# Filler transposes before a kernel's FFN become 205 unread products in twenty forms

**Trace summary.** The page is one execution under the profiler, slowest core; times in us unless marked ns, Lnnn a source line. Parts: engine busy times, 40 slices in busy tenths (PEclk is TensorE's granted clock), DMA queues, the critical chain, the costliest instruction groups (busy, mean ns, idle before and its releaser), DMA issues. The chain is left out here.

```text
span 1828.5 us, 35122 instructions
## 1 busy us (share of the span) xinstructions
PE 1790.7 (98%) x13052; PEld 1671.4 (91%) x13052; DVE 1139.2 (62%) x1790; ACT 896.3 (49%) x1350; POOL 154.3 (8%) x189
## 2 busy tenths in 40 slices
PE   6999999999999999999999999999999999999998
PEld 5999998899999788999999779999999999988886
DVE  6665555656777766766565556666666666644445
ACT  6555454555544555454444445444554444433333
POOL 1001110000100101000000000100000000033321
PEclk9999999999999999999999999999999999999999
DMA  7555555565454455665564655666656666666554
GB/s 234 168 166 152 162 156 173 183 181 179 145 158 155 148 187 168 186 192 168 171 179 144 208 160 178 193 197 192 194 184 189 190 198 193 199 197 193 192 193 139
DMA packets 235612, 326.46 MB, mean 179 GB/s; under 512 B 12432, under 2 KB 170420, under 8 KB 234896
## 3 DMA queue, kind: packets, MB, share of 16 engines
q1 hardware_dynamic: 233440, 318.61, 56.5%
q0 software_dynamic: 1808, 6.69, 1.2%
q10 hardware_dynamic: 288, 0.11, 0.0%
HBM read 323.24 MB, written 2.13 MB: 178 GB/s over the span
## 5 line engine op out<-in xcount | busy, mean ns | idle before, releaser
L1662 DVE TENSOR_TENSOR w_low<-raw,w_high 128x1024 fp32r<-128x1024 f32 x603 | 736.1, 1230 | 573.0 <-ACT w_high L1163 571.4
L1163 ACT CAST w_high<-raw 128x1024 fp32r<-128x1024 f32 x603 | 626.9, 1049 | 645.3 <-PE bank L509 330.4
L507 PE MATMUL bank<-hT_high,w_high 128*128 128x256 f32 x2608 | 728.6, 279 | 6.1 <-DVE hT_low L1679 2.8
L509 PE MATMUL bank<-hT_high,w_low 128*128 128x256 f32 x2608 | 722.7, 277 | 0.0
L508 PE MATMUL bank<-hT_low,w_high 128*128 128x256 f32 x2608 | 722.7, 277 | 0.0
L507 PEld LDWEIGHTS bank<-hT_high,w_high 128*128 128x128 f32 x2608 | 490.8, 188 | 13.2 <-issue 5.8
L509 PEld LDWEIGHTS bank<-hT_high,w_low 128*128 128x128 f32 x2608 | 490.6, 188 | 0.0
L508 PEld LDWEIGHTS bank<-hT_low,w_high 128*128 128x128 f32 x2608 | 490.4, 188 | 0.1
L515 PE MATMUL bank<-w_high,yT_high 128*128 128x512 f32 x384 | 152.2, 396 | 4.8 <-POOL yT_low L2464 2.8
L517 PE MATMUL bank<-w_high,yT_low 128*128 128x512 f32 x384 | 149.8, 390 | 0.0
L516 PE MATMUL bank<-w_low,yT_high 128*128 128x512 f32 x384 | 149.8, 390 | 0.0
(11 more groups left out here) (322 smaller groups left out, 2166.7 us busy)
## 6 DMA issues: line engine op xcount, KB each, us to landing
raw<-in_w_up SPq DMA_DIRECT2D x176, 512.0 KB, 4.5
raw<-in_w_in SPq DMA_DIRECT2D x88, 512.0 KB, 3.7
raw<-in_w_down SPq DMA_DIRECT2D x88, 512.0 KB, 4.4
raw<-in_w_swa SPq DMA_DIRECT2D x72, 512.0 KB, 4.1
raw<-in_w_c SPq DMA_DIRECT2D x50, 512.0 KB, 3.8
raw<-in_w_mlao SPq DMA_DIRECT2D x32, 512.0 KB, 3.7
raw<-in_w_swao SPq DMA_DIRECT2D x32, 512.0 KB, 4.4
raw<-in_w_out SPq DMA_DIRECT2D x32, 512.0 KB, 4.0
```

The costliest lines, as they stand in the source:

```text
L507: nc.tensor.matmul(to, h, act_h[:, chunk, :], start=first, stop=False, skip_group_check=True)
L509: return nc.tensor.matmul(to, l, act_h[:, chunk, :], start=False, stop=last, skip_group_check=True)
L1163: nc.scalar.copy(whi(tile, i, n), raw[s][:, :]).then_inc(high_made, 1)
L1662: v.tensor_tensor(wlo(tile, i, n), raw[s][:, :], whi(tile, i, n).bitcast(F32), ALU.subtract).then_inc(low_made, 1)
```

**Timings so far.**

- time, median of 2 runs: 1831.53 us (1831.21 to 1831.85)
- span of the profiled execution: 1828.5 us
- TensorE matmul busy: 1790.7 us, 98%
- TensorE weight load busy: 1671.4 us, 91%
- VectorE busy: 1139.2 us, 62%
- ScalarE busy: 896.3 us, 49%
- GpSimd busy: 154.3 us, 8%
- DMA: 326.46 MB, mean 179 GB/s

**Reference program.**

```python
mixed = jnp.concatenate([attn, ssm], axis=-1) @ w_out[l]
x = x + rms_norm(mixed, ln_mix_post[l])
h = rms_norm(x, ln_ffn_pre[l])
u = causal_depthwise_conv(h @ w_ffn_up[l], ffn_conv_w[l], ffn_conv_b[l])
gate, up = jnp.split(u, [FFN_HIDDEN], axis=-1)
f = (jax.nn.gelu(gate, approximate=True) * up) @ w_ffn_down[l]
x = x + rms_norm(f, ln_ffn_post[l])
```

**Patch.** In place of the 36 transposes stand products (float32r, stationary and moving operand both from `hT_low`) in groups by form, with three of the old transposes among them. A product's result goes to banks 4 to 7 in turn, or, with `to=4`, all of a group to one bank with only the first one clearing it. `moving=(h, e)` walks the moving operand's columns in another order, `rows` narrows the stationary operand, `at` and `moving_at` shift the operands by so many floats, `width` sets the moving columns, and `filler_halves` multiplies on 64 of the 128 rows, upper and lower by turns. Nothing reads the results.

```diff
--- before.py
+++ after.py
@@ -1087,8 +1087,49 @@
                             tile_b(T_UP + 8 * u + 4 * half + j, [to[:, 0:SEQ], to[:, SEQ:2 * SEQ]],
                                    range(4 * j, 4 * j + 4), 256, hTh, hTl, 0, DC - 1, i, 16)
 
-            for _ in range(36):
+            def filler(n, moving=None, rows=P, at=0, moving_at=0, width=SEQ, clear=lambda k: True, to=None):
+
+                flat_h = hTl[:, :, :].rearrange("p c n -> p (c n)")
+                flat_l = hTl[:, :, :].rearrange("p c n -> p (c n)")
+                for k in range(n):
+                    st = flat_h[:, SEQ * k + at:SEQ * k + at + rows]
+                    mv = flat_l[:, SEQ * (k + 1) + moving_at:SEQ * (k + 1) + moving_at + width]
+                    dst = (banks[4 + k % 4] if to is None else banks[to])[0:rows, 0:width]
+                    if moving is not None:
+                        h, e = moving
+                        mv = mv.rearrange("p (h g e) -> p g h e", h=h, e=e)
+                        dst = dst.rearrange("p (h g e) -> p g h e", h=h, e=e)
+                    nc.tensor.matmul(dst, st, mv, start=clear(k), stop=True, skip_group_check=True)
+
+            def filler_halves(n, width):
+
+                for k in range(n):
+                    half = slice(64 * (k % 2), 64 * (k % 2) + 64)
+                    nc.tensor.matmul(banks[4 + k % 2][:, 0:width], hTl[half, 15 - k, 0:P], hTl[half, k, 0:width],
+                                     start=True, stop=True, skip_group_check=True)
+
+            filler(12, to=4, clear=lambda k: k == 0)
+            filler(12)
+            for _ in range(3):
                 flip(banks[4][:, 0:P], ident)
+            filler(14, to=4, clear=lambda k: k == 0)
+            filler(1, width=512)
+            filler(14, to=4, clear=lambda k: k == 0)
+            for e in (4, 8, 16, 32, 64):
+                filler(8, moving=(2, e))
+            filler(8, moving=(4, 16))
+            filler(8, moving=(16, 4))
+            filler(10, width=P)
+            filler(10, rows=96)
+            filler(6, width=512)
+            filler(6, width=512, moving=(2, 16))
+            filler(8, moving_at=4)
+            filler(8, moving_at=16)
+            filler(8, at=4)
+            filler(8, at=16)
+            filler(8, width=384)
+            filler_halves(12, SEQ)
+            filler_halves(12, P)
             turn_ffn(0)
             turn_ffn(1)
             up_step(0)
```

**Forecast.** TensorE, multiplying for 98% of the span, was taken to bound the kernel. A 24.5 us filler less the 4.94 us slot gives +19.5 us on 1831.5, so 1851.0 us; range 1847.5 to 1861.

**Outcome.** The edit cost 1.1% of the run time.

The changed kernel takes 1852.23 us (median of 2 runs, 1851.12 to 1853.35) against 1831.53: 1.011 of the time before, 95% interval 1.0093 to 1.0128. So it is 20.7 to 20.9 us slower, where 19.5 was forecast. The first interval is 17 to 23 us wide in time: the medians alone tell the change from none (which the prediction doubted for anything under 2%), but what each term cost is read from the traces.

The account below looks back on a forecast made before the run.

Parts of the forecast that it names:

- The slot: TensorE between the projection's last product and the turn of x: 4.94 us in which filler costs nothing.
- The sum: New filler on TensorE: all terms together 24.5 us, less 4.94 us free, so +19.5 us.
- 150 full products of 256 columns: In the filler: 0.1155 us each, the middle of two paces, 17.3 us; ends 0.1133 and 0.1177 each.
- Permuted order: Filler products with reordered moving columns: plain price, 7.8 us together; other end twice that price, 15.4 us.
- rival 2: Odd filler forms are dear, permuted ones costing twice: +29.3 us, 1860.8 us; chance 0.15.
- The short ones: Ten filler products of 128 columns: changing the stationary operand holds the pace, 0.112 us each, 1.1 us.
- The halves: 24 filler products on half the rows run side by side, counting as 12: 1.4 us; in a line 2.8 us.
- What comes back: From the turn of x to the FFN's first product: still 3.95 us, so 0 gained behind the filler.
- The clock: TensorE's 3.41 us half-clock stretch behind the filler may stay, go or come twice: taken as 0, 1.5 us either way.
- rival 1: The half-clock stretch behind the filler disappears: the sum less 1.5 us, 1849.5 us; chance 0.15.
- (3): Over 2% slower, +36.6 us: permuted products over three times their price, or the FFN at the slow pace; chance 0.07.
- (4): Not slower: unread filler products aren't issued or cost next to nothing, 1831.5 us if dropped; chance 0.03.

Follow-up runs that it names:

- e1: The 36 filler transposes taken out of the kernel before, nothing in their place: 1832.08 against 1831.58 us, ratio 1.0006.
- e2: Kernel before with 40 plain unread products of 256 columns in place of the 36 transposes: 1830.37 against 1831.58 us, ratio 0.9998.
- e4: Changed kernel with its whole new filler twice over: 1876.27 against 1831.58 us for the kernel before, ratio 1.0245.
- e5: Filler replaced by ten groups of 16 plain 256-column products with varied operand offsets and tensors, transposes between; single run, 17.3 us longer than the kernel before.
- e9: Filler replaced by product groups with operands shifted by 4 or 16 floats, then narrower stationary and moving columns; single run, 37.4 us longer than the kernel before.
- e3: Kernel before with 234 filler transposes instead of 36, no unread products: 1852.96 against 1831.58 us, ratio 1.0116.
- e6: Filler replaced by twelve groups of 16 products of 256 columns with moving operands in various permuted orders; single run, 21.8 us longer than the kernel before.
- e8: Changed kernel unaltered, run again beside the kernel before: 1851.99 against 1831.13 us, ratio 1.0115.
- e10: Kernel before, unaltered, for a second profile: 1831.35 against 1831.54 us, single runs.
- e7: Kernel before plus 24 unread 256-column products in TensorE's 2.84 us wait ahead of the FFN's third weight tile: 1830.13 against 1831.13 us, ratio 0.9996.

**Why the prediction was right.**

**The slot.** 4.94 us and free up to its end: e1 and e2 show it directly, and e4 shows that beyond it each microsecond costs one.

**The sum.** 24.5 us were forecast for the filler and 25.39 came. By its terms, from start to start in the trace after:

| term | forecast us | measured us |
|---|---|---|
| 150 full products of 256 columns | 17.3 | 18.0 |
| 13 of 512 | 2.95 | 3.04 |
| 8 of 384 | 1.4 | 1.49 |
| 10 of 128 | 1.1 | 1.06 |
| 24 on half the rows | 1.4 | 1.53 |
| 3 transposes | 0.3 | 0.25 |

The term that was a little short is the first: I had set 0.1155 as the middle of two paces, and the 150 products ran at 0.1201 on average, most groups at 0.117 to 0.120. e5 and e9 show why: unshifted operands have a third pace, 0.120, which the products of the FFN's first matrix don't keep to. Their weight tiles begin 16 floats into their slots (`FIRST_IN` in the kernel), which fits, but no run moved them. And even with an offset of 16 floats the fast pace isn't taken behind every neighbour: the change's own group with that offset stood behind one with 4 and ran at 0.117. The 384 columns ran at 0.174, near the 0.170 forecast; the rest of their excess is one step of 0.268 into the products on half the rows.

**Permuted order.** I took the plain price and kept double as the other end. The seven permuted groups of 8 took 6.75 us in all, 0.1205 a product, the 6 of 512 columns 0.240 each: 8.2 us for the 62, against 7.8 by the plain price and 15.4 by rival 2. Only (2,4) and (2,8) cost more, 0.130 and 0.123; short runs alone aren't the reason, since (16,4) has runs of 4 floats too and was the cheapest at 0.114. The prediction had named steps over 0.13 as a sign of rival 2. Some steps of (2,4) reach it (0.127 to 0.132), but they are far from the doubled price of 0.227 that the rival was made of.

**The short ones.** That the change of the stationary operand holds the pace was inferred from products of 64 columns; e9 shows it by narrowing the stationary operand alone. The Trainium skill ("TensorE: Matmul & The Clock Gate", "LDWEIGHTS (loading the stationary operand)") gives a load the stationary columns over 1.2 GHz. For 128 columns that is 107 ns and for 64, an estimate by the same rule, 53 ns; e9 agrees to within some ns, with 0.111 and 0.058 to 0.060.

**The halves.** They ran in pairs, as the earlier trace rows led to expect: starts 1 to 7 ns apart, then mostly 0.106 to 0.117 to the next pair, 24 products in 1.53 us. Exceptions are 0.220 between the first and the second pair of the wide ones, 0.058 between the first two of the narrow ones, and 0.203 from the last one to the turn. Two slips of the prediction bear on this term. Its lower end, "0.7 us less" for short ones at half price, should be 0.34 (half of 6 x 0.112); its later sum uses 1.0 us and so is right. And it calls the fp32 products "two-pass": the rows show twice the time a column (0.1086 for 128, where float32r takes 0.1133 for 256), passes they don't show.

**What comes back.** Nothing was forecast to, and 3.96 us against 3.95 is what came; the second batch of transposes started 0.4 us sooner relative to the turn (0.93 in place of 1.32), and the wait behind it grew by 0.45.

**The clock.** It was counted as 0 with 1.5 us either way. Two stretches came instead of one, in both profiles of the changed kernel, +1.44 us in the first. With the filler's 20.45 that makes 21.9 us by the trace, from the last product of the projection to the FFN's second matrix, 2.4 over the forecast; the profiles' spans differ by 23.0, of which 1.1 lay ahead of the filler already (1086.19 against 1085.07). The medians say 20.7 and 20.9. That is within the spread: single runs of before go from 1829.22 to 1833.63. So the forecast is 0.95 us short by its filler terms, and setting the clock at 0 was neither confirmed nor refuted by the medians, which leave 0.3 to 0.5 us for it, within their spread. That the medians came nearer to 19.5 than the two traces is luck.

**The rivals.** The half-clock stretch did not disappear (rival 1) but doubled in the profiles compared. Odd forms were not dear (2). The FFN's pace stayed at 0.1133, and the permuted products cost a twentieth over their price, not three times it (3). The unread products were all issued (4): 172 more matmuls stand in the page, 205 less 33.

**What stays open.** Whether the second stretch belongs to the longer filler or to chance: it was there in both profiles of the changed kernel, in e5 and, as one of twice the length, in e4, but e3 and e6 had one and e9 none, and their fillers are as long or longer. One trait goes with a filler past the slot: TensorE then waits 1.99 us, not 1.54, ahead of the FFN's first product. A stretch that begins about 5 us behind the turn, soon after that wait, is in four of the seven profiles with 1.99 (after, e8, e3, e5) and in none of the four with 1.54 (before, e10, e2, e7). That fits the longer wait as a cause, but no run tried it. Which addresses make a permuted order dear. And whether a fill of the later wait (e7) gains its 1.5 us: that is 0.08% of the time, and e7's interval was 0.18% wide.

**What to carry to other kernels.**

Unread filler work on the busiest engine is free up to the moment at which the engine's next real work is ready, and costs its full length beyond; find that moment (here the new x, 5.17 us after the last product's start) before you choose how much to put there, and count instructions by the distance between starts, not by their durations. A product of this type costs at least the load of its stationary operand: with 128 stationary columns, 64 to 192 moving columns all cost the same here, and 256 hardly more. Where a few per cent of a long stream of products matter, look at the distance between starts for more than one pace.

**What the runs showed of the hardware that I had not expected.**

- The same float32r product of 128 x 256 has three paces: 0.1135, 0.1177 and 0.120 us. With both operands at multiples of 256 floats into their tensors it is 0.120 (e5); with the stationary one 16 floats on it is 0.1135 behind transposes, but 0.1177 behind products with other offsets or those of the projection, and it then stays so for at least 32 products (e9).
- 25.5 us of transposes alone held the clock at 1.00 (e3), while with nothing behind the last product it fell 2.7 us later, for 10.24 us (e1). Yet a wait of 2.84 us in the FFN left it at 1.00 in e10, so some 2.8 us without work don't always bring it down.
- Going from transposes to float32r products costs nothing, though one step looks dear: the first product starts 0.028 us after the last transpose and the second 0.20 us after that, together what two usual steps take (e5, e9).
